# Two mixing blocks on one core: the order of the products inside a weight slab, and the places of the streaming tiles in memory

## The chip, the cores and the metric

The kernel runs on one core of one Trainium2 chip. The metric is the device time of one execution in microseconds (us), and the time given is the median of three runs. TensorE does the matrix products, VectorE (DVE in the rows) and ScalarE (ACT) prepare operands and take results away, GpSimd (POOL) helps with elementwise work, and SyncE (SP) issues the loads of the weights.

## The reference, cut to what matters

A sequence of 256 positions with 2048 features goes through two blocks of two layers each. Nearly all the arithmetic is products of the activations with float32 weight matrices:

```python
for i in range(DEPTH):                       # first block, DEPTH = 2
    z = rmsnorm(x, g_mix[i]) @ w_in[i]
    ...                                      # attention, convolutions, retention
    x = x + jnp.concatenate([y_a, y_b, y_c, y_d], axis=-1) @ w_o[i]
    uf = causal_dwconv(rmsnorm(x, g_ffn[i]) @ w_up[i], w_ffn_conv[i])
    gate, up = jnp.split(uf, 2, axis=-1)
    x = x + (jax.nn.silu(gate) * up) @ w_down[i]
    x = x + (p[i] @ w_pe[i]) * jax.nn.sigmoid(rmsnorm(x, g_pe[i]) @ w_pg[i])
...                                          # second block: in-projection, four kinds of attention, out-projection, 2 layers
```

## The kernel before, in words

Each weight matrix is cut into slabs that are read from HBM one after another, 610 in all. A slab has 16 chunks of 128 rows (11 for w_down), and each chunk is a 128 by 128 piece that TensorE loads as its stationary operand. The activations stand transposed in SBUF: 16 chunks of 128 features by 256 positions (T = 256).

Products in float32 are made of rounded parts. ScalarE copies a slab from `raw` to `whi`, rounded to the matrix format (line 1145), and VectorE writes the rest `raw - whi` into `wlo` (line 1611), which lies over `raw`. The activations are kept in the same way: a chunk of `H` holds 256 columns of the rounded value and behind them 256 columns of the rest. Three products are added up for each chunk: rounded weight times rounded activation, rounded weight times rest, and rest of the weight times rounded activation. In most runs (`streams_both`) the first two are one matmul of 512 columns, the high product (line 634), and the third is one of 256 columns, the low product (line 638). VectorE adds the two halves of the bank afterwards. The runs differ in what streams:

- `H` streams in most runs. `G`, the gated activations, streams in the runs called down.
- The first two slabs of nine runs are opened by `high_first` (lines 582, 584, 593), whose 96 matmuls all have 256 columns.
- The first four slabs of each ret run are matmuls of 256 columns, three to a chunk (lines 636 to 638).
- The runs kv, qn and qr stream `cq`, in 120 matmuls of 256 columns a layer (lines 730 to 734). The run pe streams `pT_hl`, in 96 matmuls of 256 columns a layer (lines 688 to 692).
- In 40 value slabs (lines 661 to 663) the roles are exchanged: `H` is stationary and the weights stream, 512 columns at a time, 24 matmuls to a slab.

Each engine works in its own written order, and semaphores tie them. Before a slab TensorE waits for `lo_ready`, which says that its low weights are there, and for the bank (`evac`). Behind the slab it raises `slab_done`, on which VectorE empties the bank and SyncE loads the slab that is four further on into the same slot (`RAW = 4` slots). ScalarE and VectorE split three slabs ahead. The small matmuls of the attention parts stand at fixed places in the order of slabs: `within_first` and `within_slab` at the ninth chunk of a slab, `behind_first` and `after_slab` behind it. `advance` at the thirteenth chunk lets the run pg issue a sum for the norm in its first slab. In the last slab of five runs (`HANDED`) TensorE tells after every four chunks that their part of `H` is free.

Tiles lie in SBUF one behind another in the order of the allocations. Their places in bytes within a partition, modulo 512, are: `H`, `wlo` (`raw`) and `whi` 128; `pT_hl` 320; `z`, `cq` and `G` 224. Every chunk of an operand starts a multiple of 512 bytes behind its tile's start. So `H` lies 0 bytes off the weights modulo 512, `cq` and `G` lie 96 off, and `pT_hl` 192.

Of the kernel before, what the change touches and what calls it, by code (L numbers as in the profile page):

```python
# [27 lines left out]
P = 128  # L28
T = 256
# [12 lines left out]
RAW = 4  # L42
# [160 lines left out]
def streams_both(key):  # L203

    return key[0] in ("zq", "zkr", "cfg", "cfa", "sc", "rg", "wo", "up", "down", "pg", "wout", "gla", "misc", "fox", "diff", "moba", "gates")
# [50 lines left out]
def _build(nc, d, out, ctx):  # L256
    def sb(name, shape, dt=F32):
        return ctx.enter_context(nc.sbuf_tensor(name, shape, dt))


    x = sb("x", [P, DC, T])
    H = sb("H", [P, DC, 2 * T], F32R)
    area_raw = nc.sbuf_tensor("raw", [P, RAW, 2048], F32)
    raw = area_raw.__enter__()
    area_raw.__exit__(None, None, None)
    wlo = sb("wlo", [P, RAW, 2048], F32R)
    whi = sb("whi", [P, RAW, 2048], F32R)
# [29 lines left out]
    small = sb("small", [P, T])  # L297
    small2 = sb("small2", [P, T])

    area = nc.sbuf_tensor("z", [P, 32, T], F32)  # L300
    z = area.__enter__()
    area_y = nc.sbuf_tensor("y", [P, DC, T], F32)
# [18 lines left out]
    def S(name):  # L321
        if name not in sems:
            sems[name] = ctx.enter_context(nc.semaphore(name))
        return sems[name]

    def C(name, a=0, b=None):
        at, w = CONST_AT[name]
        return cst[:, at + a:at + (w if b is None else b)]
# [8 lines left out]
    HANDED = ("wo", "pg", "wout", "rg", "gates")  # L337
    runs, by, h_free = [], {}, {}
    sources = {"qn": cq, "qr": cq, "kv": cq[:, 4:6, :]}
    for key, _, _, kt, m, count, _, _ in slab_table():  # L340
        src = sources.get(key[0], H)
        if key[0] == "down":
# [23 lines left out]
    def bank_of(r, n):  # L366

        return bank[(n + r.turn) % 4]
# [31 lines left out]
    STAGES = [key for key, _ in FIRST]  # L400
# [20 lines left out]
    def advance(beside, stages=2):  # L421

        for _ in range(stages if beside is not None else 0):
            next(beside, None)
# [135 lines left out]
    def _(pe):  # L560
# [6 lines left out]
        def high_first(key, h_base, order, middle):  # L567

            r = by[key]
            rank = list(range(r.kt)) if order is None else [order.index(c) for c in range(r.kt)]  # L570
            chunks = list(range(r.kt)) if order is None else order
            for u in range(2):
                n = r.first + u
                pe.wait_ge(S("lo_ready"), n + 1)
                if n >= 4:
                    pe.wait_ge(S("evac"), n - 3)
                b = bank_of(r, n)
                for k in chunks:
                    if u == 0:
                        pe.wait_ge(S("h_hi"), h_base + rank[k] + 1)  # L580
                    w = slice(k * r.m, (k + 1) * r.m)
                    pe.matmul(b[:, 0:T], whi[:, n % RAW, w], r.src[:, k, 0:T], start=k == chunks[0], stop=False,  # L582
                              skip_group_check=True)
                    pe.matmul(b[:, 0:T], wlo[:, n % RAW, w], r.src[:, k, 0:T], start=False, stop=k == chunks[-1],  # L584
                              skip_group_check=True)
            middle()
            for u in range(2):
                n = r.first + u
                b = bank_of(r, n)
                for k in chunks:  # L590
                    if u == 0:
                        pe.wait_ge(S("h_ready"), h_base + rank[k] + 1)
                    last = pe.matmul(b[:, T:2 * T], whi[:, n % RAW, k * r.m:(k + 1) * r.m], r.src[:, k, T:2 * T],  # L593
                                     start=k == chunks[0], stop=k == chunks[-1], skip_group_check=True)
                last.then_inc(S("slab_done"), 1)

        def run(key, operand=None, beside=None, base=None, free=None, order=None, high=None, middle=None):


            r = by[key]  # L600
            if high is not None:
                high_first(key, high, order, middle or (lambda: None))
            for i, j in groups(pe, r, 0):
                if high is not None and isinstance(i, int) and 4 * i + j < 2:
                    continue
                n = r.first + j
                opening = isinstance(i, int) and n + 4 * i == 0
                if not opening:
                    pe.wait_ge(S("lo_ready"), n + 4 * i + 1)
                if r.value is not None and 4 * i + j >= r.value:  # L610
                    value_slab(r, 4 * i + j - r.value)
                    if base is not None:
                        (behind_first if key[0] in STAGES else after_slab)(key[1], base + 4 * i + j)
                    continue
                if not (isinstance(i, int) and n + 4 * i < 4):
                    pe.wait_ge(S("evac"), n + 4 * i - 3 if not isinstance(i, int) else bank_free.get(n + 4 * i, n + 4 * i - 3))
                if free is not None:
                    free(j)
                b = bank_of(r, n)
                for at in range(r.kt):  # L620
                    k = at if order is None else order[at]
                    if opening and at == 0:
                        pe.wait_ge(S("h_ready"), 12)
                    if opening and at % 4 == 0:
                        pe.wait_ge(*((S("lo_ready"), 1) if at == 12 else (S("lo_part"), at // 4 + 1)))
                    if at == r.kt * 6 // 8:
                        advance(beside, 1)
                    if base is not None and at == r.kt // 2:
                        (within_first if key[0] in STAGES else within_slab)(key[1], base + 4 * i + j)
                    if operand is not None and j == 0 and (i == 0 if isinstance(i, int) else r.loop):  # L630
                        operand(k)
                    w = slice(k * r.m, (k + 1) * r.m)
                    if streams_both(key):
                        pe.matmul(b[0:r.m, :], whi[:, n % RAW, w], r.src[:, k, :], start=at == 0, stop=False)  # L634
                    else:
                        pe.matmul(b[0:r.m, 0:T], whi[:, n % RAW, w], r.src[:, k, 0:T], start=at == 0, stop=False)
                        pe.matmul(b[0:r.m, 0:T], whi[:, n % RAW, w], r.src[:, k, T:2 * T], start=False, stop=False)
                    last = pe.matmul(b[0:r.m, 0:T], wlo[:, n % RAW, w], r.src[:, k, 0:T], start=False,  # L638
                                     stop=at == r.kt - 1)
                    if key[0] in HANDED and isinstance(i, int) and 4 * i + j == r.count - 1 and at in (3, 7, 11):  # L640
                        last.then_inc(S("h_free"), 1)
                last.then_inc(S("slab_done"), 1)
                advance(beside, 1)
                if base is not None:
                    (behind_first if key[0] in STAGES else after_slab)(key[1], base + 4 * i + j)
# [422 lines left out]
        for l in range(L):  # L1068
# [3 lines left out]
            n = by["kv", l].first  # L1072
# [37 lines left out]
        for t in range(2):  # L1110
            last = pe.matmul((pS, pT)[t][:, 0:1], w4[:, 0, t * P:(t + 1) * P], ones[:, 0:1], start=False, stop=True,
                             skip_group_check=True)
        last.then_inc(S("last_sums"), 1)
        pe.wait_ge(S("last_inverse"), 1)
        for t in range(2):
            last = pe.matmul(pX[:, t * P:(t + 1) * P], inv_rms[:, t:t + 1].to_broadcast([P, P]), C("ident"),
                             start=True, stop=True, skip_group_check=True)
# [4 lines left out]
    def _(act):  # L1122
# [79 lines left out]
        def h_hi(src, name, base):  # L1202

            for c in range(DC):
                if name:
                    act.wait_ge(S(name), base + c + 1)
                act.activation(H[:, c, 0:T], src(c), ACT.Copy).then_inc(S("h_hi"), 1)

        def x_hi(g, l, name, base, lo=0, hi=DC, handed=None):

            for c in range(lo, hi):
# [4 lines left out]
                act.wait_ge(*((S(f"x_in{c // 4}"), 16) if name == "x_in" else (S(name), base + c + 1)))  # L1216
                act.activation(H[:, c, 0:T], x[:, c, :], ACT.Copy, scale=col(g, l, c)).then_inc(S("h_hi"), 1)

# [30 lines left out]
        def beside_first(l, s):  # L1249
# [64 lines left out]
            if s == 40:  # L1314
                act.wait_ge(S("evac"), by["sc", l].first + 12)
                act.wait_ge(S("cf_y"), 4 * (l + 1))
                for c in range(12):
                    act.wait_ge(S("h_free"), h_free["rg", l] + c // 4 + 1)
                    act.activation(H[:, c, 0:T], y[:, c, :], ACT.Copy).then_inc(S("h_hi"), 1)
            if 13 <= s < 29:  # L1320
# [12 lines left out]
        def y_split_1(l, lo, hi):  # L1333

            for c in range(lo, hi):
                act.wait_ge(S("ret_gated"), 4 * l + c - 11)
                act.activation(H[:, c, 0:T], y[:, c, :], ACT.Copy).then_inc(S("h_hi"), 1)

# [140 lines left out]
        def y_split(l, k):  # L1479

            act.wait_ge(S("y_gated"), 16 * l + (k + 5 if k < 10 else k - 9 if k < 14 else k + 1))
            c = Y_ORDER[1][k]
            act.activation(H[:, c, 0:T], y[:, c, :], ACT.Copy).then_inc(S("h_hi"), 1)

# [778 lines left out]
```

## Time and profile before

| | |
|---|---|
| time of the runs | median 3403.39 us (3398.33 to 3408.09) |
| span of the profiled execution | 3398.6 us, first to last instruction |
| TensorE busy | 3366.2 us, 99% |
| VectorE busy | 2614.4 us, 77% |
| ScalarE busy | 1531.5 us, 45% |
| GpSimd busy | 862.4 us, 25% |
| weights read | 600.80 MB, the 16 DMA engines about half busy |

Of the profiled execution only the span is recorded, no device time of its own. The busy time of TensorE counts from the start of a matmul to its modelled end, and matmuls overlap: one of 512 columns is shown as about 0.40 us long while the next starts 0.23 us after it. What a matmul costs in a dense stretch is therefore the distance from its start to the next start, here called its pace.

### The profile page before, as it was taken

How to read it: one execution, taken by the hardware profiler on the slowest of the kernel's cores; microseconds unless marked ns; L12 is line 12 of the kernel's file. 1: busy time of each engine (PE TensorE's matmuls, PEld its weight loads, DVE VectorE, ACT ScalarE, POOL GpSimd, SP SyncE). 2: the span in 40 equal slices, each digit the busy share in tenths (PEclk: the TensorE clock that was granted, in tenths of full speed). 3: DMA queues.
4: the chain of work that ended last, by engine and by line, in shares of the span. 5: the costliest groups of instructions: out<-in, count | busy, mean ns of one | idle time of the engine just before them, and what ended most of it. 6: DMA issues, size and time to landing. Idle time of an engine off the chain costs nothing. (4 is left out here: it accounts for less than half of the span.)

```text
span 3398.6 us, 53679 instructions
## 1 busy us (share of the span) xinstructions
PE 3366.2 (99%) x20334; PEld 2929.1 (86%) x20334; DVE 2614.4 (77%) x3392; ACT 1531.5 (45%) x1642; POOL 862.4 (25%) x633
## 2 busy tenths in 40 slices
PE   8999999999999999999999999999999999999998
PEld 7988888888888889888888888888888888888887
DVE  8887788787786878886887787867867866677865
ACT  5654443343433555544443433435444444444443
POOL 0332323122122423314322120214422003150004
PEclk9999999999999999999999999999999999999999
DMA  6445555555555554455555555555544445544454
GB/s 236 148 150 174 186 185 186 176 205 173 199 178 187 203 177 165 137 174 186 185 186 172 201 180 202 174 187 197 193 166 149 165 171 186 178 162 149 167 179 149
DMA packets 90647, 605.21 MB, mean 178 GB/s; under 512 B 10192, under 2 KB 10352, under 8 KB 29296
## 3 DMA queue, kind: packets, MB, share of 16 engines
q1 hardware_dynamic: 89424, 599.83, 51.6%
q10 hardware_dynamic: 1056, 3.11, 0.3%
q8 instruction: 110, 1.80, 0.2%
q14 instruction: 57, 0.47, 0.0%
HBM read 600.80 MB, written 2.10 MB: 177 GB/s over the span
## 5 line engine op out<-in xcount | busy, mean ns | idle before, releaser
L634 PE MATMUL bank<-H,whi 128*128 128x512 f32 x6496 | 2295.3, 398 | 15.2 <-DVE H L1667 13.2
L638 PE MATMUL bank<-H,wlo 128*128 128x256 f32 x6624 | 1857.5, 280 | 0.0
L1145 ACT ACTIVATE whi<-raw 128x2048 fp32r<-128x2048 f32 (+2 forms) x609 | 1093.6, 1796 | 1106.9 <-DMA raw<-in_slabs_down 264.7
L1611 DVE TENSOR_TENSOR wlo<-raw,whi 128x2048 fp32r<-128x2048 f32 (+2 forms) x609 | 1327.1, 2179 | 246.2 <-ACT whi L1145 239.8
L634 PEld LDWEIGHTS bank<-H,whi 128*128 128x128 f32 x6496 | 1217.7, 187 | 311.6 <-issue 20.8
L638 PEld LDWEIGHTS bank<-H,wlo 128*128 128x128 f32 x6624 | 1251.6, 189 | 0.7
L634 PE MATMUL bank<-G,whi 128*128 128x512 f32 x1408 | 493.3, 393 | 0.0
L508 POOL TENSOR_TENSOR sqtmp<-tmp 128x256 f32<-128x256 f32 x88 | 219.0, 2489 | 880.5 <-DVE tmp L2191 880.5
L638 PE MATMUL bank<-G,wlo 128*128 128x256 f32 x1408 | 392.9, 279 | 0.0
L634 PEld LDWEIGHTS bank<-G,whi 128*128 128x128 f32 x1408 | 263.8, 187 | 63.0
L638 PEld LDWEIGHTS bank<-G,wlo 128*128 128x128 f32 x1408 | 263.8, 187 | 0.0
L1545 ACT ACTIVATE G<-sqtmp 128x256 f32 (+1 forms) x88 | 36.8, 418 | 401.5 <-POOL sqtmp L508 401.5
L1632 DVE TENSOR_REDUCE tmp<-bank 128x256 f32<-128x512 f32 x216 | 148.9, 689 | 81.2 <-PE bank L638 78.9
L481 POOL TENSOR_TENSOR sqtmp<-x 128x256 f32<-128x256 f32 x119 | 140.0, 1176 | 252.6 <-DVE x L1686 193.1
L1685 DVE TENSOR_TENSOR x<-x,bank 128x256 f32 (+1 forms) x192 | 80.5, 419 | 148.5 <-PE bank L638 148.5
L486 POOL TENSOR_TENSOR sqacc<-sqacc,sqtmp 128x256 f32<-128x256 f32 x119 | 190.7, 1603 | 9.4
L526 POOL TENSOR_TENSOR z<-z,y 128x255 f32<-128x255 f32 (+14 forms) x120 | 121.5, 1013 | 280.6 <-ACT y L1362 264.5
L1632 DVE TENSOR_REDUCE z<-bank 128x256 f32<-128x512 f32 x132 | 91.0, 689 | 113.9 <-PE bank L638 112.9
L481 POOL TENSOR_TENSOR sqacc<-x 128x256 f32<-128x256 f32 x8 | 16.2, 2030 | 595.0 <-DVE x L1686 555.0
L661 PE MATMUL bank<-whi,H 128*128 128x512 f32 x320 | 128.9, 403 | 0.0
L663 PE MATMUL bank<-whi,H 128*128 128x512 f32 x320 | 125.0, 391 | 0.0
L662 PE MATMUL bank<-wlo,H 128*128 128x512 f32 x320 | 124.7, 390 | 0.0
(387 smaller groups left out, 2876.5 us busy)
## 6 DMA issues: line engine op xcount, KB each, us to landing
raw<-in_slabs_up SPq DMA_DIRECT2D x176, 1024.0 KB, 4.9
raw<-in_slabs_down SPq DMA_DIRECT2D x128, 704.0 KB, 4.0
raw<-in_slabs_wo SPq DMA_DIRECT2D x32, 1024.0 KB, 4.9
raw<-in_slabs_pg SPq DMA_DIRECT2D x32, 1024.0 KB, 4.9
raw<-in_slabs_gates SPq DMA_DIRECT2D x32, 1024.0 KB, 4.9
raw<-in_slabs_wout SPq DMA_DIRECT2D x32, 1024.0 KB, 4.9
raw<-in_slabs_sc SPq DMA_DIRECT2D x24, 1024.0 KB, 4.8
raw<-in_slabs_fox SPq DMA_DIRECT2D x24, 1024.0 KB, 5.0
```

What stands on the lines that cost most here:

```text
L481: pool.tensor_tensor((sqtmp if c else sqacc)[:], x[:, c, :], x[:, c, :], ALU.mult).then_inc(S("pool_sq"), 1)
L486: ins = pool.tensor_tensor(sqacc[:], sqacc[:], sqtmp[:], ALU.add)
L508: pool.tensor_tensor(act_f[:], tmp[:, 3, :], tmp[:, 2, :], ALU.mult).then_inc(S("act_f32"), 1)
L526: pool.tensor_tensor(o[:, s:T], o[:, s:T], product[:, done["tap"] % TAP_RING, s:T], ALU.add).then_inc(S("cf_pool"), 1)
L634: pe.matmul(b[0:r.m, :], whi[:, n % RAW, w], r.src[:, k, :], start=at == 0, stop=False)
L638: last = pe.matmul(b[0:r.m, 0:T], wlo[:, n % RAW, w], r.src[:, k, 0:T], start=False, stop=at == r.kt - 1)
L661: pe.matmul(b[:], high, whi[:, n % RAW, w], start=k == 0, stop=False)
L662: pe.matmul(b[:], high, wlo[:, n % RAW, w], start=False, stop=False)
L663: last = pe.matmul(b[:], low, whi[:, n % RAW, w], start=False, stop=k == DC - 1)
L1145: act.activation(whi[:, n % RAW, 0:w], raw[:, n % RAW, 0:w], ACT.Copy).then_inc(S("hi_ready"), 1)
L1611: dve.tensor_tensor(wlo[:, n % RAW, 0:w], raw[:, n % RAW, 0:w], whi[:, n % RAW, 0:w].bitcast(F32), ALU.subtract).then_inc(S("lo_ready"), 1)
L1632: return dve.tensor_reduce(dst, b[0:m, :].rearrange("p (h t) -> p t h", h=2), AX, ALU.add)
```

## The change

Inside a slab of a `streams_both` run all high products are issued first, and the low products behind them in the same order of chunks. In the last slab of a `HANDED` run this is done in groups of four chunks, and the very first slab of the program and the runs that don't stream both halves keep their order. Small matmuls that stood at the ninth chunk now stand ahead of the thirteenth high product, and the `advance` that stood at the thirteenth chunk stands ahead of the fifth low product.

Three unused tiles move others: 192 bytes ahead of `H`, 320 behind it, and 96 ahead of `z`. Modulo 512 `H`, `z`, `cq` and `G` then start at 320, `wlo` and `whi` still at 128, and `pT_hl` still at 320. Each tile that streams against weights lies 192 bytes off them.

```diff
     x = sb("x", [P, DC, T])
+    sb("ahead_of_H", [P, 48])
     H = sb("H", [P, DC, 2 * T], F32R)
+    sb("behind_H", [P, 80])
...
+    sb("ahead_of_z", [P, 24])
     area = nc.sbuf_tensor("z", [P, 32, T], F32)
...
-                for at in range(r.kt):
-                    k = at if order is None else order[at]
...
-                    if at == r.kt * 6 // 8:
-                        advance(beside, 1)
-                    if base is not None and at == r.kt // 2:
-                        (within_first if key[0] in STAGES else within_slab)(key[1], base + 4 * i + j)
...
-                    last = pe.matmul(b[0:r.m, 0:T], wlo[:, n % RAW, w], r.src[:, k, 0:T], start=False,
-                                     stop=at == r.kt - 1)
...
+                handed = key[0] in HANDED and isinstance(i, int) and 4 * i + j == r.count - 1
+                step = 1 if opening or not streams_both(key) else 4 if handed else r.kt
+                for first in range(0, r.kt, step):
+                    chunks = range(first, min(first + step, r.kt))
+                    for at in chunks:
+                        k = at if order is None else order[at]
...
+                        if base is not None and at == (r.kt * 3 // 4 if step == r.kt else r.kt // 2):
+                            (within_first if key[0] in STAGES else within_slab)(key[1], base + 4 * i + j)
+                        if operand is not None and j == 0 and (i == 0 if isinstance(i, int) else r.loop):
+                            operand(k)
+                        w = slice(k * r.m, (k + 1) * r.m)
+                        if streams_both(key):
+                            pe.matmul(b[0:r.m, :], whi[:, n % RAW, w], r.src[:, k, :], start=at == 0, stop=False)
...
+                    for at in chunks:
+                        k = at if order is None else order[at]
+                        w = slice(k * r.m, (k + 1) * r.m)
+                        if at == (r.kt // 4 if step == r.kt else r.kt * 6 // 8):
+                            advance(beside, 1)
+                        last = pe.matmul(b[0:r.m, 0:T], wlo[:, n % RAW, w], r.src[:, k, 0:T], start=False,
+                                         stop=at == r.kt - 1)
+                        if handed and at in (3, 7, 11):
+                            last.then_inc(S("h_free"), 1)
```

On TensorE, in the middle of the first slab of the run cfg in layer one, where the small sums of line 743 stand, the order before is this:

```order
L634 MATMUL bank<-H,whi 128x512
L638 MATMUL bank<-H,wlo 128x256
L743 MATMUL pX<-ones,w 128x1 x4
L743 MATMUL pX<-ones,z 128x1 x2
L634 MATMUL bank<-H,whi 128x512
L638 MATMUL bank<-H,wlo 128x256
```

and of the change, where the line numbers of these operations are 639, 648 and 753:

```order
L639 MATMUL bank<-H,whi 128x512 x12
L753 MATMUL pX<-ones,w 128x1 x4
L753 MATMUL pX<-ones,z 128x1 x2
L639 MATMUL bank<-H,whi 128x512 x4
L648 MATMUL bank<-H,wlo 128x256 x16
```

The high and the low products took turns sixteen times in a slab; now sixteen of one kind are followed by sixteen of the other, and the small sums stand behind twelve high products where they stood behind eight pairs.

On TensorE, at the end of the run rg and the start of the run wo behind it, the change has these rows. The last slab of rg is handed over in fours (its last two groups are shown), and `high_first` (lines 585 and 587 of the change) follows with its own order:

```order
L639 MATMUL bank<-H,whi 128x512 x4
L648 MATMUL bank<-H,wlo 128x256 x4
L639 MATMUL bank<-H,whi 128x512 x4
L648 MATMUL bank<-H,wlo 128x256 x4
L585 MATMUL bank<-H,whi 128x256
L587 MATMUL bank<-H,wlo 128x256
```

Only the order inside the slab's groups moved here; `high_first` itself is as it was. No matmul is added or taken away, and no other engine's order is changed.

## Rows read from the trace of the kernel before

**Rows 1.** The page, part 1: the span, and TensorE's busy time and matmuls.

```profile
span 3398.6 us, 53679 instructions
PE 3366.2 (99%) x20334; PEld 2929.1 (86%) x20334; DVE 2614.4 (77%) x3392; ACT 1531.5 (45%) x1642; POOL 862.4 (25%) x633
```

**Rows 2.** Groups by line: high and low products; count, then busy us, mean ns.

```profile
L634 PE MATMUL bank<-H,whi 128*128 128x512 f32 x6496 | 2295.3, 398 | 15.2 <-DVE H L1667 13.2 <-DVE wlo L1611 2.0
L638 PE MATMUL bank<-H,wlo 128*128 128x256 f32 x6624 | 1857.5, 280 | 0.0
L634 PE MATMUL bank<-G,whi 128*128 128x512 f32 x1408 | 493.3, 393 | 0.0
```

**Rows 3.** Timeline of TensorE (start us, length us): up's second run, down's first run.

```profile
507.75 0.40 PE L634 MATMUL bank<-H,whi 128*128 128x512 f32 x1
...
632.12 0.40 PE L634 MATMUL bank<-G,whi 128*128 128x512 f32 x1
...
693.73 0.39 PE L634 MATMUL bank<-H,whi 128*128 128x512 f32 x1
```

**Rows 4.** Timeline of TensorE: a pair at the end of rg in layer two.

```profile
1500.02 0.40 PE L634 MATMUL bank<-H,whi 128*128 128x512 f32 x1
1500.26 0.28 PE L638 MATMUL bank<-H,wlo 128*128 128x256 f32 x1
1500.37 0.40 PE L634 MATMUL bank<-H,whi 128*128 128x512 f32 x1
```

**Rows 5.** Timeline of TensorE: first and last of 64 matmuls in high_first, layer two.

```profile
1500.72 0.28 PE L582 MATMUL bank<-H,whi 128*128 128x256 f32 x1
...
1508.28 0.28 PE L584 MATMUL bank<-H,wlo 128*128 128x256 f32 x1
```

**Rows 6.** Timeline of TensorE: first and last of the 48 matmuls of kv.

```profile
104.60 0.28 PE L730 MATMUL bank<-cq,whi 128*128 128x256 f32 x1
...
110.23 0.29 PE L734 MATMUL bank<-cq,wlo 128*128 128x256 f32 x1
```

**Rows 7.** Timeline of TensorE: first and last of the 96 matmuls of pe.

```profile
1122.68 0.28 PE L688 MATMUL bank<-pT_hl,whi 128*128 128x256 f32 x1
...
1133.47 0.28 PE L692 MATMUL pX<-pT_hl,wlo 128*128 128x256 f32 x1
```

**Rows 8.** Timeline of TensorE: first and last of fifteen matmuls in a value slab.

```profile
2462.74 0.39 PE L662 MATMUL bank<-wlo,H 128*128 128x512 f32 x1
...
2465.91 0.39 PE L661 MATMUL bank<-whi,H 128*128 128x512 f32 x1
```

**Rows 9.** The waits of TensorE: us in total, times, longest.

```profile
PE bank L634 <- DVE H L1667: 13.2, 1, 13.2
PE pX L916 <- POOL w L546: 3.0, 8, 0.8
PE pX L792 <- DVE y L1823: 2.0, 2, 1.0
```

**Rows 10.** Stretches: length, busy us (count) of PE, PEld, DVE, ACT, POOL; PEclk, DMA, GB/s.

```profile
30.00:120.00 90.00, 90.00 (x562) 80.80 (x561) 84.70 (x128) 51.82 (x54) 12.20 (x11) 0.99 0.52 178
180.00:270.00 90.00, 88.70 (x505) 75.21 (x504) 82.54 (x114) 40.80 (x46) 22.94 (x22) 1.00 0.46 156
1400.00:1470.00 70.00, 68.98 (x405) 58.55 (x404) 64.28 (x88) 30.44 (x32) 13.42 (x14) 1.00 0.51 171
2640.00:2700.00 60.00, 60.00 (x345) 51.05 (x344) 53.41 (x93) 29.74 (x49) 3.29 (x3) 1.00 0.47 161
3120.00:3180.00 60.00, 60.00 (x346) 50.99 (x344) 53.53 (x91) 28.41 (x47) 3.31 (x3) 1.00 0.49 169
```

**Rows 11.** Groups by line and DMA issues: the split of a slab, and its load.

```profile
L1145 ACT ACTIVATE whi<-raw 128x2048 fp32r<-128x2048 f32 (+2 forms) x609 | 1093.6, 1796 | 1106.9 <-DMA raw<-in_slabs_down 264.7
L1611 DVE TENSOR_TENSOR wlo<-raw,whi 128x2048 fp32r<-128x2048 f32 (+2 forms) x609 | 1327.1, 2179 | 246.2 <-ACT whi L1145 239.8
raw<-in_slabs_up SPq DMA_DIRECT2D x176, 1024.0 KB, 4.9
```

More of the change, by code:

```diff
@@ L619, in run @@
                 b = bank_of(r, n)
-                for at in range(r.kt):
-                    k = at if order is None else order[at]
[L622 to L625, printed above, removed]
-                    if at == r.kt * 6 // 8:
-                        advance(beside, 1)
-                    if base is not None and at == r.kt // 2:
-                        (within_first if key[0] in STAGES else within_slab)(key[1], base + 4 * i + j)
[L630 to L637, printed above, removed]
-                    last = pe.matmul(b[0:r.m, 0:T], wlo[:, n % RAW, w], r.src[:, k, 0:T], start=False,
-                                     stop=at == r.kt - 1)
-                    if key[0] in HANDED and isinstance(i, int) and 4 * i + j == r.count - 1 and at in (3, 7, 11):
-                        last.then_inc(S("h_free"), 1)
@@ new lines, in run @@
+                handed = key[0] in HANDED and isinstance(i, int) and 4 * i + j == r.count - 1
[4 more added lines that the diff above has]
+                        k = at if order is None else order[at]
+                        if opening and at == 0:
+                            pe.wait_ge(S("h_ready"), 12)
+                        if opening and at % 4 == 0:
+                            pe.wait_ge(*((S("lo_ready"), 1) if at == 12 else (S("lo_part"), at // 4 + 1)))
+                        if base is not None and at == (r.kt * 3 // 4 if step == r.kt else r.kt // 2):
[5 more added lines that the diff above has]
+                            pe.matmul(b[0:r.m, :], whi[:, n % RAW, w], r.src[:, k, :], start=at == 0, stop=False)
+                        else:
+                            pe.matmul(b[0:r.m, 0:T], whi[:, n % RAW, w], r.src[:, k, 0:T], start=at == 0, stop=False)
+                            pe.matmul(b[0:r.m, 0:T], whi[:, n % RAW, w], r.src[:, k, T:2 * T], start=False, stop=False)
+                    for at in chunks:
[7 more added lines that the diff above has]
+                            last.then_inc(S("h_free"), 1)
```

## The prediction

> **What bounds the kernel now.** I read the page first. TensorE is busy for 3366.2 of 3398.6 us [rows 1], and its list of waits is short: one wait of 13.2 us at the start of the program, before the first operands exist, and a few of 1 us [rows 9]. VectorE is the next engine with 2614.4 us. So the time is the number of matmuls times their pace, and a change that alters the pace alters the time directly, as long as the other engines keep up.
>
> Next come the groups by line. The high and low products of the slabs are 6496 pairs on `H` and 1408 on `G` [rows 2], 7904 in all. Their mean lengths (398 and 280 ns) overlap, so I take the pace from the timeline, start to start. The first down run has 16 slabs of 11 pairs between 632.12 and 693.73 us: 61.61 us over 176 pairs is 350.1 ns a pair. The up run ahead of it has 352 pairs in 124.37 us, 353.3 ns each, with the starts of its slabs in it [rows 3]. One pair looked at closely is 0.24 us for the high and 0.11 us for the low product [rows 4].
>
> Is that dense? The granted clock is 1.00 of full speed in these stretches, which is the level of 2.4 GHz [rows 10]. 512 and 256 columns at one column per tick are 213.3 and 106.7 ns, together 320.0. A pair pays 30 ns more than its columns, in stretches in which nothing else is waited for. That excess is 237 us over 7904 pairs, and it is what this change can touch.
>
> **What the excess depends on.** The kernel before holds its own experiment, because some matmuls of the same size stream from tiles that lie elsewhere.
> - 256 columns from `H`, 0 bytes off the weights: 63 steps in 7.56 us, 120.0 ns each [rows 5]. Excess 13.3 ns.
> - 256 columns from `cq`, 96 off: 47 steps in 5.63 us, 119.8 ns each [rows 6]. Excess 13.1.
> - 256 columns from `pT_hl`, 192 off: 95 steps in 10.79 us, 113.6 ns each [rows 7]. Excess 6.9.
>
> The runs of the last two views have the same pattern of three products, so the place is the plainest difference between them. I read it as a collision between the stream and the load of the next weights, which run at once; a distance of 192 bytes takes away half, and 96 nothing. A row for 512 columns at 192 does not exist. At 0 there are the value slabs, with the roles exchanged: 14 steps in 3.17 us, 226.4 ns [rows 8], an excess of 13.1. So in sequences of equal matmuls the excess belongs to the matmul (or its weight load), not to its columns.
>
> **The change part by part.**
>
> *High and low apart.* At 0 off, sixteen equal high products and sixteen equal low ones would take 226.4 + 120.0 = 346.4 ns a pair. Alternating they take 350.1. The order alone is worth 3.7 ns a pair, 29 us over the pairs that change.
>
> *The pads.* For the low product I take 113.6, a row at this very distance. For the high product the ends are 213.3 (no excess) and 226.4 (no help), and beyond that a loss (the third rival). I take the excess of the 256 columns, since at 0 the two sizes had the same one: 213.3 + 6.9 = 220.2. The pair is then 333.8, which is 16.3 ns less than 350.1. All pairs but the sixteen of the first slab change: 7888 x 16.3 = 128.6 us. Taking 350.1 as the old pace leaves the delays at slab starts, which show as 353.3 in the up run, as they are.
>
> *Other matmuls on moved tiles.* `high_first` opens nine runs with 96 matmuls of 256 columns (864), and the ret runs have 384 more: 1248 x (120.0 - 113.6) = 8.0 us. `cq` moves from 96 to 192: 240 x 6.2 = 1.5 us. The 960 value matmuls stream the weights and hold `H`, so that the distance has the other sign, and no row shows this case. The ends are -6.3 ns and +6.3 ns each (6 us either way); as the distance is of the same size I take half of the gain, 3 us.
>
> *Moved positions.* The sums inside a slab stood behind 8 pairs (2.80 us) and stand behind 12 high products (2.64 us). What they wait for was ready, as the waits show [rows 9]; without that cover the price would be 0.16 us at each place. The wait for low weights stands ahead of a slab's first product both before and after, so putting the low products behind lets no slab start earlier. In the first slab of pg each high product waits for its chunk of `H`. If those chunks came slower than the products, 16 low products (1.8 us) would now be left over at the end in each layer; 192 matmuls of pe and this run's place behind them cover that, and pg shows no wait for `H` in the list. Cost nothing.
>
> *What hides the rest.* Three slabs of 16 pairs now give 16.0 us, in which a load (4.9), ScalarE's copy (1.8) and VectorE's subtraction (2.2) need 8.9 [rows 11]. That holds. If it did not, TensorE would wait at every slab. VectorE is tighter. In five stretches of 370 us it is busy for 338.5 us, 91% [rows 10]; 4% less time makes that 95%, and its work comes in chains. The loss lies between nothing and all that TensorE gains there, 4.1% of 370, 15 us. I take 8. GpSimd and the DMA engines, at 25% and about half, stay far from it.
>
> **Sum.** 128.6 + 8.0 + 1.5 + 3 - 8 = 133 us. The profiled execution would span 3398.6 - 133 = 3265.6 us. The median of the runs is 4.8 us above that span, so 3270 us for the median.
>
> **The rivals.**
> 1. *The pads help the 256 columns alone.* The high product stays at 226.4, the pair is 340.0, and 7888 x 10.1 = 80 us plus 9.5 from the other 256-column matmuls, less 5 for VectorE, leave 3319 us. For it: no row has 512 columns at 192. Against: both sizes had the same excess at 0.
> 2. *The place does nothing*, and pe was quick for another reason, such as what other engines did meanwhile. The order alone gives 29 us, 3374 us. Against it: 120.0 and 119.8 were measured at two quite different times, and the 95 steps of pe are even. The Trainium skill speaks for this rival: SBUF — State Buffer, Who interferes with whom, gives TensorE two independent read ports, one for the stream and one for the weights, and says that it never waits on anyone. By that rule the pads change nothing; the trace does not agree, with 113.6 against 120.0 ns for equal matmuls.
> 3. *The long streams collide more at 192, and it is slower.* The distance is not a matter of more being better: 96 gave nothing. If sixteen high products in a row took more than 237.7 ns, the change would lose (350.1 less 113.6 is 236.5, and the 9.5 us of the others are another 1.2). At 0.24 us, as one pair has it now [rows 4], the new pair is 353.6, and 7888 x 3.5 = 28 us less 9.5 make 3422 us. For it: that pair shows that 512 columns can pay 27 ns.
> 4. *The excess all but goes.* Halfway between 333.8 and 320.0 is 326.9, another 54 us: 3216 us. For it: under 512 columns a load that the stream disturbs has twice the time. The formula for the back-to-back gap in the Trainium skill, TensorE: Matmul & The Clock Gate, gives about 325 ns for such a pair, an estimate; no dense row of float32 parts here is as quick.
> 5. *VectorE becomes the bound.* It loses the whole gain of the five stretches (15 us) and half of the gain in the up runs, where 176 slabs [rows 11] of 5.3 us make 940 us and half of 4% is 20: 27 us more than I took, 3297 us. For it: 91% busy. Against: 91% is not 100%, and the split is three slabs ahead.
>
> **How the numbers follow.** My forecast gets 0.62, with its own range of 3250 to 3290. The rivals get 0.10, 0.05, 0.05, 0.10 and 0.08 in their order. 3232 to 3325 holds the forecast, rivals 1 and 5 and the slow part of 4, a little over 8 in 10. About 0.3% (10 us) is what a measurement of this kernel can tell from no change. Only rival 3 is slower: 0.05; between rivals 2 and 3 a little lies near zero: 0.02; faster 0.93.
>
> **What would show it.** In the profile after: the first down run (176 pairs on `G`) in about 58.7 us instead of 61.6, if each pair takes 333.8; within a slab of `H` starts 0.22 us apart sixteen times, then 0.11 sixteen times; `high_first` at 113.6 ns; and pe still at 113.6. High products at 0.226 would be rival 1, all at their old paces rival 2. The gain should be spread over the whole span, in proportion to the pairs. New waits of TensorE on `bank` or `wlo` above some 10 us in total would be rival 5. The forecast is wrong most easily in the pace of the high products, since each nanosecond of it is 7.9 us.

## The result, and the profile after

The changed kernel takes 3373.47 us (3372.77 to 3374.43, 4 runs) beside 3404.19 us of the kernel before on the same chip: a ratio of 0.9912, 95% interval 0.9899 to 0.9925. It is faster by 0.9%, where 3.9% were forecast, and the time lies outside the stated range of 3232 to 3325 us. The sign was right, the size was more than four times too large.

The page of the changed kernel, part 1, against [rows 1]:

```profile
span 3371.7 us, 53679 instructions
PE 3336.6 (99%) x20334; PEld 2895.6 (86%) x20334; DVE 2610.3 (77%) x3392; ACT 1529.8 (45%) x1642; POOL 863.3 (26%) x633
```

TensorE is still the bound, and its waits are what they were [rows 9]:

```profile
PE bank L639 <- DVE H L1677: 13.7, 1, 13.7
PE pX L926 <- POOL w L549: 3.4, 6, 0.9
PE bank L639 <- DVE wlo L1621: 2.2, 2, 1.4
```

So the missing gain was not given back in waits; it must lie in the pace. The timeline of TensorE (start us, length us) at the places of [rows 3], the start of the second up run, of the first down run and of what follows:

```profile
500.57 0.39 PE L639 MATMUL bank<-H,whi 128*128 128x512 f32 x1
...
622.59 0.62 PE L639 MATMUL bank<-G,whi 128*128 128x512 f32 x2
...
684.03 0.39 PE L639 MATMUL bank<-H,whi 128*128 128x512 f32 x1
```

This up run went from 353.3 ns a pair to 122.02 us / 352 = 346.6, the down run from 350.1 to 61.44 us / 176 = 349.1. The forecast was 333.8. A slab of the up run, with sixteen equal matmuls merged into a row, tells which product it is:

```profile
561.58 3.89 PE L639 MATMUL bank<-H,whi 128*128 128x512 f32 x16
565.31 1.98 PE L648 MATMUL bank<-H,wlo 128*128 128x256 f32 x16
567.13 3.89 PE L639 MATMUL bank<-H,whi 128*128 128x512 f32 x16
```

Start to start, the low products take 1.82 us / 16 = 113.8 ns, as forecast (113.6). The high ones take 3.73 / 16 = 233.1 ns, not 220.2: 12.9 ns too many.

The other matmuls that the forecast spoke of are the runs pe and kv and a value slab, for [rows 6 to 8]:

```profile
105.83 0.28 PE L740 MATMUL bank<-cq,whi 128*128 128x256 f32 x1
...
111.16 0.28 PE L744 MATMUL bank<-cq,wlo 128*128 128x256 f32 x1
1112.41 0.28 PE L698 MATMUL bank<-pT_hl,whi 128*128 128x256 f32 x1
...
1123.17 0.28 PE L702 MATMUL pX<-pT_hl,wlo 128*128 128x256 f32 x1
2434.31 0.39 PE L671 MATMUL bank<-whi,H 128*128 128x512 f32 x1
...
2437.51 0.39 PE L673 MATMUL bank<-whi,H 128*128 128x512 f32 x1
```

kv fell to 5.33 us / 47 = 113.4 ns, pe stayed at 113.3, and the value slab went from 226.4 to 3.20 / 14 = 228.6.

### The profile page after: what moved, and what is told of

Same layout as the page of the kernel before. It is cut to its first block and busy times, and to the rows that moved or that the text cites. A ratio compares the mean times of both kernels' runs of the same rounds, so it can differ in the third digit from the quotient of the medians.

```text
span 3371.7 us, 53679 instructions
## 1 busy us (share of the span) xinstructions
PE 3336.6 (99%) x20334; PEld 2895.6 (86%) x20334; DVE 2610.3 (77%) x3392; ACT 1529.8 (45%) x1642; POOL 863.3 (26%) x633
## 5 line engine op out<-in xcount | busy, mean ns | idle before, releaser
L639 PE MATMUL bank<-H,whi 128*128 128x512 f32 x6496 | 1606.2, 397 | 15.9 <-DVE H L1677 13.7
L639 PEld LDWEIGHTS bank<-H,whi 128*128 128x128 f32 x6496 | 1186.9, 188 | 278.4 <-issue 21.3
L648 PEld LDWEIGHTS bank<-H,wlo 128*128 128x128 f32 x6624 | 833.1, 188 | 39.7
L648 PE MATMUL bank<-H,wlo 128*128 128x256 f32 x6624 | 852.3, 277 | 0.0
L639 PE MATMUL bank<-G,whi 128*128 128x512 f32 x1408 | 348.7, 394 | 0.0
L639 PEld LDWEIGHTS bank<-G,whi 128*128 128x128 f32 x1408 | 254.8, 188 | 52.2
L648 PEld LDWEIGHTS bank<-G,wlo 128*128 128x128 f32 x1408 | 182.2, 188 | 11.7
L648 PE MATMUL bank<-G,wlo 128*128 128x256 f32 x1408 | 184.3, 279 | 0.0
```

## The experiments

A word on distances: the changed kernel puts the streams 192 bytes off the weights modulo 512. The first measurement below showed that 0 and 256, 32 and 288 and so on give the same paces, so distances are told modulo 256 from there on.

**1. The paces alone.** Sixteen tiles at sixteen distances, cut to the tiles and the three series on each:

```diff
+for k in range(16):
+    X.append(sb(f"at{32 * k}b", [P, 4, 512], F32R))
+    sb(f"gap{k}b", [P, 8])
...
+series(X[k], bank[0], (512,), 32)
+series(X[k], bank[1], (256,), 32)
+last = series(X[k], bank[2], (512, 256), 32)
```

> This program leaves the two blocks out and measures paces alone: TensorE streams from sixteen tiles that lie 0, 32, 64 to 480 bytes off the weights modulo 512, with nothing else at work: 32 matmuls of 512 columns, 32 of 256, and 16 pairs of both in turns, for each distance, twice. Theory A (the distance sets the pace, for each size by a rule of its own): 256 columns at about 120 ns at 0 and 96 and 113.6 at 192, as in the traces; 512 columns at about 227 at 0 and 233 at 192, and some other distance nearer to 220 or 216. Theory B (only 256 columns mind the distance; a long stream pays its 13 to 20 ns for another reason, such as the other engines' traffic or the writing of PSUM): 512 columns at one pace at all sixteen distances, either some 227 to 234 (PSUM) or near 216 (traffic, which is absent here).

Means of one series each, in ns, from its third start to the last start of the same size in the trace:

```
off the weights     0      32      64      96     128     160     192     224
512 columns       227.0   233.4   229.1   233.2   232.4   234.1   233.4   233.4
256 columns       120.0   116.7   117.8   120.0   119.9   117.2   117.8   118.6
pair in turns     353.6   346.9   353.2   350.4   350.5   346.9   352.9   353.4
```

In the profile, as stretches (length, busy us of TensorE and count, which has those that overlap the edges): 32 starts of 512 columns at 0, the same at 192, and 32 starts of 256 columns at 192.

```profile
307.41:314.69 7.28, 7.28 (x34) 1.00 0.00 0
408.28:415.75 7.47, 7.47 (x35) 1.00 0.01 2
415.75:419.52 3.77, 3.77 (x34) 1.00 0.00 0
```

Theory B falls: long streams mind the distance too, by 7 ns. Theory A holds for them, with no other engine at work, so the other engines' traffic is not needed for it. What a matmul takes beyond its columns at 2.4 GHz is called its toll from here on: at 192 a long stream pays 20 ns where at 0 it pays 14, the reverse of what I had carried over from the short ones. But 256 columns at 192 show 117.8 here and 113.6 in [rows 7]. That is not explained by distance.

**2. The order alone, and the pads alone.** The first is the changed kernel without the three unused tiles, the second the old kernel with them.

> The new order without the three unused tiles; all tiles lie where they lay before. Theory A with the value slabs as the measure (512 columns at distance 0 take 226.4 ns in sequences): pairs of 226.4 + 120.0 = 346.4 ns, 29 us faster than before, and so as fast as the whole change, 3374 us. Rival (the order does nothing, the gain of the change is the 256 columns at their new distance): pairs stay near 350 and the time near 3403 us.

> The three unused tiles with the old order, high and low in turns. Theory A: the low products and the other 256-column matmuls may take 113.6 ns also in turns, and the high ones 234 as in the changed kernel: pair 348, about 15 us of the pairs and 9.5 of the others, 3380 us. Rival (in turns the pair has one pace of about 350 whatever the distance, as on H at 0 and on G at 96): only the 9.5 us of the 256-column runs, 3394 us.

The order alone: 3390.94 us, ratio 0.9968 (0.9955 to 0.9980), 0.3% faster. The pads alone: 3419.6 us, ratio 1.0051 (1.0035 to 1.0068), 0.5% slower. Each for itself does little or harm, and together they win more than either. A slab with the order alone:

```profile
560.58 3.82 PE L636 MATMUL bank<-H,whi 128*128 128x512 f32 x16
564.24 2.08 PE L645 MATMUL bank<-H,wlo 128*128 128x256 f32 x16
566.15 1.32 PE L636 MATMUL bank<-H,whi 128*128 128x512 f32 x5
```

228.8 ns for the high and 119.4 for the low products, 348.2 a pair. So in the new order the pads win 5.6 ns on the low products and lose 4.3 on the high ones. With the pads alone, in turns, and in the run pe:

```profile
560.13 0.40 PE L637 MATMUL bank<-H,whi 128*128 128x512 f32 x1
560.37 0.28 PE L641 MATMUL bank<-H,wlo 128*128 128x256 f32 x1
560.49 0.40 PE L637 MATMUL bank<-H,whi 128*128 128x512 f32 x1
...
1129.35 0.28 PE L691 MATMUL bank<-pT_hl,whi 128*128 128x256 f32 x1
...
1140.54 0.28 PE L695 MATMUL pX<-pT_hl,wlo 128*128 128x256 f32 x1
```

The pair shown takes 0.36 us; over the first down run a pair takes 353.3 ns, as in the measurement alone. And pe, whose code and whose distance to the weights are those of the kernel before, takes 11.19 us / 95 = 117.8 ns here, where [rows 7] and the run with the order alone, on the same chip as this one, have 113.6. The row on which my forecast rested holds for one and the same place only sometimes.

**3. Two places for two kinds of weights.** The program measures 8 places of whi by 8 of wlo, in both orders; the second kernel uses the pair that theory A would choose. The first three lines are cut from the measurement, the others from the kernel, against the change.

```diff
+for tiles, name in ((hi, "hi"), (lo, "lo")):
+    for k in range(8):
+        tiles.append(sb(f"{name}{32 * k}b", [P, 2048], F32R))
...
-    sb("ahead_of_H", [P, 48])
-    sb("behind_H", [P, 80])
+    sb("ahead_of_wlo", [P, 80])
...
+    sb("ahead_of_whi", [P, 48])
...
-    sb("ahead_of_z", [P, 24])
+    sb("ahead_of_z", [P, 40])
```

> The two blocks are left out. H, eight places of whi and eight of wlo, each pair of them measured with 4 slabs of 16 high and then 16 low products, and with 4 slabs in turns; nothing else at work. In names the number is how far the weights lie behind H, modulo 256 (192 off, as in the changed kernel, is called 64). Theory A (each product pays by its own distance): the high ones are shortest, about 227 ns, where whi is 0 off, whatever place wlo has, and the low ones shortest, 113 to 117, at another place, so that the best grouped pair, about 342 ns, has two different distances. Rival (the stream is caught in a rhythm that both sizes set together): high products of one and the same whi change by several ns with the place of wlo, also in the middle of their sixteen.

> The new order, with places of their own: whi 0 off H (as in the kernel before), wlo 192 off (as in the changed one), G 0 off whi modulo 256 and 192 off wlo. Theory A: high products at 227 to 230 as in the run with the order alone, low ones at 114 as in the changed kernel, pair 343 ns, about 35 to 40 us faster than the changed kernel: 3335 us. Rival (the rhythm of the high products spoils the low ones or the reverse): no faster than the changed kernel, 3373 us.

High products stayed within 227.6 to 230.6 ns with whi at 0, whatever place wlo had: theory A. Low products with wlo at "64", which is 192 off, were 113.6 behind high ones at "64", but 117.9 behind high ones at "0": the rival. High products with whi 64 off took 229 to 230 ns beside seven places of wlo and 233.5 beside the eighth, which is the rival too. In the kernel it went the same way, 228.7 for the high and 117.7 for the low products on the mean, and the time is 3371.92 us, ratio 0.9912 (0.9895 to 0.9928): no faster than the changed kernel. A slab:

```profile
562.05 2.05 PE L648 MATMUL bank<-H,wlo 128*128 128x256 f32 x16
563.94 3.82 PE L639 MATMUL bank<-H,whi 128*128 128x512 f32 x16
567.59 0.64 PE L648 MATMUL bank<-H,wlo 128*128 128x256 f32 x4
```

**4. The width of the weights.** The same stream with loads of fewer columns, then with one slice of weights or one chunk of H throughout.

```diff
+last = pe.matmul(bank[n // DC][0:m, 0:w], hi[i][:, P * k:P * k + m], H[:, k, 0:w],
+                 start=k == 0, stop=k == DC - 1, skip_group_check=True)
```

> The two blocks are left out. Sequences of 64 equal matmuls at three distances (H is 0, 192 and 32 off the weights, modulo 256), with loads of 128, 64 and 32 weight columns, then with one and the same weights in each, then with one and the same chunk of H. Theory A in its stronger form (a stream and a load of the next weights that run at once meet at the same place in memory and one waits, once or more often for each load): the excess over the columns, 13.7 ns for 512 columns and 13.3 for 256 at distance 0, falls to about half with 64 weight columns, 220 and 113, and to a quarter with 32. Rival (the excess is a fixed toll of a matmul, such as the change of weights): it stays at 13 ns whatever the weights' width. One set of weights or one chunk of H changes the distance from product to product and should move the paces by some ns if theory A holds, not at all under the rival.

With 128, 64 and 32 weight columns, 512 columns took 226.7, 229.9 and 231.6 ns at 0 and 233.3, 232.7 and 231.0 at 192; 256 columns took 120.0, 113.4 and 113.3 at 0, but 113.3, 119.0 and 113.3 at 192. Equal weights or an equal chunk left the paces of this program as they were, within 0.3 ns (226.7 and 120.0 at 0, 233.3 and 113.4 at 192). The 256 columns at 0 do what the stronger form of theory A says, but the 512 columns at 0 get slower with a narrower load, and at 192 nothing follows it. A toll that grows steadily with the load is not seen: the stronger form falls. The paces do change with the load's width, and why is open.

**5. Rhythm.** In groups of 1, 2, 4, 8 and 16, with nothing else at work.

```diff
+for first in range(0, DC, step):
+    for k in range(first, first + step):
+        high(bank[s], hi[i], k)
+    for k in range(first, first + step):
+        last = low(bank[s], lo[j], k)
```

> The two blocks are left out. Six pairs of places, each with the high and low products in turns of 1, 2, 4, 8 and 16, four slabs each, nothing else at work. Theory C (a stream keeps a rhythm that it was started in: the pace of a product depends on the distance and also on what ran ahead of it): at one and the same places the pair moves by up to 7 ns with the size of the groups, without a steady trend, and low products at 192 off show 113 in some groupings and 118 in others. Theory A (each product pays by its own distance alone): the pair is the same for 2, 4, 8 and 16 but for the changes of kind, so that it moves evenly with the number of changes.

At 0 the pair took 346.7, 348.3, 350.8, 349.2 and 347.9 ns with growing groups, at 192 353.3 and then 346.7 four times, with whi at 0 and wlo at 192 off 346.7, 353.3, 350.0, 347.5 and 346.2. The other three choices of places moved between 345 and 353. There is no steady trend in the number of changes, so theory A alone doesn't do.

The plainest rows stand in the kernel before itself. Its four up runs in a layer are in turns at distance 0, with the same code and the same places. The second, in [rows 3], took 353.3 ns a pair; the third starts there at 693.73, right behind the first down run, and ends where the next down run starts:

```profile
815.76 0.40 PE L634 MATMUL bank<-G,whi 128*128 128x512 f32 x1
```

That is 122.03 us / 352 = 346.7 ns a pair. In both layers the four up runs take 353.3, 353.3, 346.7 and 346.7, evenly from slab to slab. As stretches, with the columns of [rows 10], the second and the third up run show equal work of the other engines within 10% and an equal granted clock:

```profile
507.75:632.12 124.37, 124.37 (x706) 107.79 (x705) 103.87 (x132) 50.34 (x45) 36.58 (x22) 1.00 0.52 178
693.73:815.76 122.03, 122.03 (x706) 107.59 (x705) 102.69 (x130) 50.22 (x44) 33.68 (x20) 1.00 0.53 183
```

So in one trace equal code at equal places has two paces, and the plainest difference is what ran ahead. The same two paces came with nothing else at work, for one and the same loop in turns at distance 0, in the measurement of experiment 3 and in this one, 48 pairs each (the former first; the two ran on different chips, so by themselves they leave the chip as a cause):

```profile
71.50 0.40 PE L303 MATMUL bank<-H,hi0b 128*128 128x512 f32 x1
...
88.46 0.40 PE L303 MATMUL bank<-H,hi0b 128*128 128x512 f32 x1
```

```profile
49.22 0.39 PE L303 MATMUL bank<-H,hi0b 128*128 128x512 f32 x1
...
65.86 0.39 PE L303 MATMUL bank<-H,hi0b 128*128 128x512 f32 x1
```

16.96 us / 48 = 353.3 ns, and 16.64 / 48 = 346.7. Theory C is borne out: a dense stretch is caught in a pace and keeps it. Each of the 64 stretches in turns of experiment 3 kept its pace within 1 ns over its last three slabs; these paces lie between 344 and 354, most often at 346.7 and 353.3. What in the preceding work chooses the pace no run shows.

**6. Places taken from the measurements.** The three best of the measurements in the kernel, and then the best place of the new order in the old one. The edit of thirty_two against the kernel before:

```diff
+    sb("ahead_of_H", [P, 8])
...
+    sb("behind_H", [P, 120])
...
+    sb("ahead_of_z", [P, 48])
```

sixty_four and sixty_four_turns have 16, 112 and 56 in these three lines. own_two has 56 ahead of `wlo`, 72 ahead of `whi` and 40 ahead of `z`.

> The old order, high and low in turns, with H, z, cq and G 32 bytes off the weights modulo 256 instead of 0 and 96. If the paces measured with nothing else at work hold in the kernel, pairs take 346.8 ns where they took 350.5 and the 256-column matmuls on H 116.7 for 120: about 34 us less, 3368 us, as good as the change without its order. If the kernel's own traffic and its breaks set the rhythm instead, pairs stay at 350 or more: 3400 us.

> The new order, with H, z, cq and G 64 bytes off the weights modulo 256 instead of 192. If the paces measured with nothing else at work hold, high products take 229.3 and low ones 116.3, pair 345.6 against 348.6 in the changed kernel: 3350 us. If not, 3373 us or more.

> The new order, whi 0 off H and G, wlo 32 off them modulo 256. If the paces measured with nothing else at work hold, high products take 228.9 and low ones 116.6, pair 345.5: 3350 us. If the low products fall into the pace that they had with their own place before, 117.5 after 230, it is 3372 us.

> The old order, high and low in turns, with H, z, cq and G 64 off the weights modulo 256, the places of the fastest version so far. If place and order can be priced apart, this place is worth in the old order what it is in the new one (3391 to 3359, 31 us): 3371 us. If the rhythm of the order decides what a place is worth, the pairs take the 353.3 ns that they took in turns with nothing else at work: 353.3 less 350.5 is 22 us more than before, 3420 us.

own_two has whi at 0 and wlo at 32 off. Paces a pair, from the starts of the up and down runs of [rows 3]. pe keeps its distance to the weights in all versions but the last two, where `wlo` moved against it. Each ratio is to the kernel before, measured beside the version on its chip (3400.61 to 3404.19 us):

```
version                        up      down    pe      time us    ratio (95%)
before (later up runs 346.7)   353.3   350.1   113.5   3404.19
new order, 192 (the change)    346.6   349.1   113.3   3373.47    0.9912 (0.9899 to 0.9925)
new order, places of before    347.9   353.0   113.6   3390.94    0.9968 (0.9955 to 0.9980)
old order, 192                 353.3   353.3   117.8   3419.60    1.0051 (1.0035 to 1.0068)
old order, 32                  346.7   346.7   117.8   3373.51    0.9920 (0.9903 to 0.9936)
old order, 64                  353.3   353.3   117.8   3420.31    1.0058 (1.0042 to 1.0075)
new order, 64                  344.8   344.5   117.8   3359.44    0.9874 (0.9857 to 0.9890)
new order, 0 and 192           346.2   346.7   118.3   3371.92    0.9912 (0.9895 to 0.9928)
new order, 0 and 32            345.4   346.1   119.8   3368.15    0.9899 (0.9883 to 0.9916)
```

The paces measured with nothing else at work hold in the kernel to a nanosecond or three a pair, and only in the kernel before do the up runs differ among themselves. Old order at 32 was expected at 3368 and came at 3373.5, new order at 64 at 3350 and came at 3359; the value slabs, with the roles exchanged, cost some of it (233 ns at both places for 227). own_two was expected at 3350, or at 3372 if the low products fell back, and came at 3368: the up pairs at the expected pace, 345.4 ns, but with two thirds of the gain that was hoped for. The distance of 64 is worth 31 us in the new order beside the places of before and costs 20 us in the old one: order and place can't be priced apart. New order at 64 is the fastest version, 1.3% below the kernel before and 14 us below the change. Its up and down runs:

```profile
500.70 0.39 PE L639 MATMUL bank<-H,whi 128*128 128x512 f32 x1
...
622.07 0.39 PE L639 MATMUL bank<-G,whi 128*128 128x512 f32 x1
...
682.71 0.39 PE L639 MATMUL bank<-H,whi 128*128 128x512 f32 x1
```

**7. What the toll needs.** Experiment 1 again with two-byte columns, and float32 series with a stream or a load that stands still (one column repeated).

```diff
-    W = sb("W", [P, 2048], F32R)
+    W = sb("W", [P, 4096], mybir.dt.bfloat16)
...
+stream = H[:, k, 0:1].to_broadcast([P, w]) if "stream" in still else H[:, k, 0:w]
+weights = hi[i][:, P * k:P * k + 1].to_broadcast([P, P]) if "weights" in still else hi[i][:, P * k:P * k + P]
```

> The two blocks are left out. The first measurement of sixteen distances again, with bf16 tiles instead of float32 ones, half the bytes in each column of the stream and of the weights. If the toll comes from reading four-byte columns out of the memory (stream and weights meeting there), it falls to a few ns and no longer minds the distance: 512 columns at 216, 256 at 109. If it belongs to every matmul with a change of weights, 512 columns stay at 227 to 234 and 256 at 117 to 120.

> The two blocks are left out. Sequences of 64 equal float32 matmuls at three distances (H 0, 192 and 32 off the weights modulo 256), each in four ways: as in the kernel; with a stream that repeats one column; with a load that repeats one weight column; with both. If the toll comes from a stream and a load that sweep over the same memory and meet, it goes (512 columns near 216, 256 near 109) as soon as one of the two stands still, or at least as both do, as it went with columns of two bytes. If it comes from the four-byte columns themselves, whatever they are read from, the paces stay at 227 to 233 and 113 to 120.

With bf16 every distance gives the same: 215.8 ns for 512 columns, 109.2 for 256, 325.0 for the pair. At 192, 32 starts of each size:

```profile
381.22:388.13 6.91, 6.91 (x35) 1.00 0.01 2
388.13:391.62 3.49, 3.49 (x33) 1.00 0.00 0
```

The float32 series of 512 columns at 192, 64 starts to a stretch: as in the kernel, stream standing, load standing, both.

```profile
129.60:144.53 14.93, 14.93 (x66) 1.00 0.00 0
144.53:158.34 13.81, 13.81 (x65) 1.00 0.01 1
158.34:173.17 14.83, 14.83 (x65) 1.00 0.00 0
173.17:186.98 13.81, 13.81 (x65) 1.00 0.00 1
```

233.3, 215.8, 231.7 and 215.8 ns. The toll of 512 columns falls to that of bf16 when the stream stands still and stays when the load does; then it no longer minds the distance either (231.6 to 231.7 at all three). 256 columns take 111.7 at all distances with the stream still, 2.5 ns more than with bf16. With the load still they take 113.3, 120.0 and 113.3 at 0, 192 and 32, where with a moving load they take 120.0, 113.3 and 117.7: a toll that is there in both cases, shifted. So it is the moving stream of four-byte columns that pays, and the place and the movement of the load shift how much.

## Why the prediction failed, point by point

*What bounds the kernel* was right: TensorE at 99%, and the time follows the paces. *The terms that are not pairs* were about right: `high_first`, the ret runs and `cq` were to give 9.5 us, and their series are shorter by 3.5, about 3 and 2.2 us in the trace, near 9; the value slabs, for which the row was missing, lost 1 instead of winning 3. VectorE was to take 8 us back and took next to nothing: the list of waits is unchanged. That does not test the term, since TensorE became 0.9% quicker and not 4%.

*The step that failed* is the price of the high product: "I take the excess of the 256 columns, since at 0 the two sizes had the same one: 213.3 + 6.9 = 220.2". It took 233.1 in the slab shown and 233.1 on the mean over the kernel, hardly less than the 233.6 that it took in turns before. Over 7888 pairs, 13 ns are 102 us, nearly all of the 106 us between the 133 us forecast and the 27 us by which the span fell. The low product, forecast at 113.6, took 114.9 on the mean. An equality seen at one distance was carried to another at which only one size had a row. Both ends that I named for it, 213.3 and 226.4, were too low; the true one lay beyond, on the side of the third rival, by which the change loses above 237.7.

*The order alone* was priced at 3.7 ns a pair and 29 us. At the places of before it gave 11: pairs on `H` took 347.9 where 346.4 were forecast, and pairs on `G`, 96 off, went up from 350.1 to 353.0.

*Why the row misled* goes deeper than the size. I had read 113.6 against 120.0 as the effect of the place. The place does matter, as the sixteen distances show. But pe at an unchanged distance takes 113.3 to 117.8 ns depending on the version around it, and the up runs of the kernel before 353.3 or 346.7. The row was one of several paces that the place allows. The same holds for the 353.3 of [rows 3], which I had put down to delays at slab starts: the slabs of that run take 353 ns a pair evenly, and the next up run, with as many slab starts, takes 346.7. That 350.1 came close to the mean of all old pairs (350.9) was luck.

*The second rival* named almost the measured time (3374 us), by luck, for a reason that was wrong: the pads are not idle, and the order alone gives 3391. Its rule, from the Trainium skill, SBUF — State Buffer, Who interferes with whom, that TensorE's two read ports are independent and that it never waits, is not borne out for four-byte operands: pads alone make 0.5% here. *The fourth rival's* figure does hold, but elsewhere: the estimate of 325 ns a pair by the formula of the Trainium skill, TensorE: Matmul & The Clock Gate, Back-to-back issue gap, was measured to the nanosecond with bf16 tiles. With float32 parts no up or down run of any version came below 344.

*What stays open:* which part of the path reads four-byte columns in a way that a stream pays 7 to 20 ns, why that settles into one pace and not another (most often 346.7 or 353.3 a pair in turns), and what chooses among them. So the forecast's 220.2 is answered by a measured 233.1, but no run says why it is 233. The runs show that the toll needs a moving stream of four-byte columns and no other engine, that the distance to the weights modulo 256 and what ran ahead shift it, and that it doesn't steadily shrink with narrower loads. A bf16 load beside a float32 stream was not tried.

## What to carry to other kernels

A pace read from one stretch of a dense trace is a state, not a constant: before pricing thousands of matmuls by it, find a second stretch with the same code and place. Where order and place both set the pace, try them together and measure the paces in a program that does nothing else; here that gave the paces of four versions of the kernel to within 3 ns a pair and their times to within 0.6%, which is half of the largest gain. And a term that carries nine tenths of a sum needs a row at its own size and place, or a range as wide as its ignorance.

## What the runs showed of the hardware that I had not expected

- Float32 streams of 512 columns, with a load of 128 new weight columns each, take 227 to 234 ns and 256 columns 113 to 120, where bf16 takes 215.8 and 109.2 at any place.
- The dependence on place has a period of 256 bytes: 0 and 256, 32 and 288, up to 224 and 480 agree to 0.2 ns.
- A float32 stream that repeats one column is as fast as bf16 for 512 columns (215.8 ns), whether or not the load moves.
- Equal pairs of products at equal places ran at 353.3 ns a pair in two up runs of a layer and at 346.7 in the next two, in one trace of the kernel before.
- The versions with high and low in turns vary more from run to run (3 to 10 us) than those with sixteen of a kind in a row (0.6 to 2.3 us). That their paces are chosen anew in each run would fit, but is not shown, as one run of each was traced.
